# A transformer pair on one core: opening with the value rows, four groups of bias rows, re-ordered joints, and a halved 64-key level

## The chip, the cores and the metric

One Trainium2 chip, one of its cores. The time of a kernel is the device time of one execution in microseconds (us). The kernel before was run three times and is told by the median. One further execution was recorded by the hardware profiler; every duration and every wait below comes from that one.

## The reference

256 tokens of width 1024 pass through three layers, all in float32: two layers of a first block (neighbourhood attention, then differential attention; each followed by a gated FFN with a convolution and by a gated addition), and one layer of a second block (SwiGLU, a mixer of a gated linear recurrence and causal attention, SwiGLU, a gated addition).

```python
def first_block(x, p, norm_g, ...):
    for i in range(DEPTH):                       # DEPTH = 2
        h = rms_norm(x, g[0])
        if i % N_MIXERS == 0:
            m = neighborhood_attention(h, na_w_qkv[j], na_rpb[j], na_w_o[j])
        else:
            m = diff_attention(h, da_w_qkv[j], da_lambda[j], da_subln_g[j], da_w_o[j], t5_table, lambda_init)
        x = x + rms_norm(m, g[1])
        f = conv_glu_ffn(rms_norm(x, g[2]), ffn_w_in[i], ffn_conv_w[i], ffn_conv_b[i], ffn_w_out[i])
        x = x + rms_norm(f, g[3])
        gate = jax.nn.sigmoid(rms_norm(x, g[4]) @ ple_w_gate[i])
        x = x + gate * (p[i] @ ple_w_proj[i])
    return x

def hgrn2_chunkwise(q, log_f, k, v):             # the recurrence of the mixer
    ...
        diff = b[:, :, :, None, :] - b[:, :, None, :, :]
        decay = jnp.exp(jnp.where(causal, diff, -jnp.inf))
        scores = jnp.einsum('bhtd,bhsd,bhtsd->bhts', q_c, k_c, decay)
```

## The kernel before

**Products.** Every weight matrix comes in as slabs of 128 partitions x 2048 float32 (1 MB). SP issues their DMAs into three buffers `raw`. ACT (`feed`, L729) copies a slab into the first part `w_hi`, VectorE (DVE, `feed`, L1314) subtracts it and keeps the rest as `w_lo`; both have a ring of five. The activations are split in the same way into `hT_hi` and `hT_lo`. A product is three matmuls (`product3`, L2012 to L2014): high by high, low by high, high by low. `hi_done` and `lo_done` count slabs, `used` counts slabs that TensorE (PE) is through with.

**Tiles and phases.** The tokens stand in two tiles of 128. Phases run in order: 0 neighbourhood attention, 1 FFN, 2 gated addition, 3 differential attention, 4 FFN, 5 gated addition, 6 SwiGLU, 7 the mixer, and so on. At the start of a phase each tile is normalised (`normed`, L1353), turned by PE (`turn_x`, L2069), and split in eight steps (`tile_parts`): ACT makes the high part of a 128x128 block (L748), DVE the low part (L1336), and two blocks share a bank, so the two engines alternate. The blocks come in the order `BLOCKS` or that of `split_order`.

**Order.** Nothing is scheduled at run time: each engine runs a list written out by hand (`attention0`, `attention3`, `ffn`, ..., once for each engine), and semaphores tie the lists together. `BANK_ORDER`, `COLUMN_SLABS` and `VALUE_SLABS` say in which order the two attentions' banks and slabs come. In attention, `half_columns` makes queries and keys, `value_rows(ph, half, kh, t)` the values, `unit_scores`, `unit_turn` and `unit_values` the scores, the turned weights and the outputs of a pair of heads, `output_turn` and `output_piece` the product with the output matrix.

**The opening.** PE has only small work until the first tile has been turned and split; `keep_busy(n)` fills that time with n matmuls on the identity whose result nobody reads. `first_columns` then makes the first two column groups for both tiles. GpSimd (POOL) casts slab 0's high part (L613), ACT those from slab 1 on. The relative bias rows (16 DMAs, `load_rpb`) are issued by SP between slab 2 and slab 3.

**The levels.** The recurrence's scores are made in one piece per power of two (`level(i)`, L2541). Level 0 is the 64-key one: of each 128x128 product only the quarter of later queries by earlier keys is wanted, and `copy_predicated` with the mask `lmask` copies it into `A`, which POOL has cleared.

```python
            turn_x(0, 0)
            keep_busy(8)
            for ph, kind in enumerate(PHASES):
                if kind in ("na", "da"):
                    if ph == 0:
                        turn_x(0, 1)
                        keep_busy(2)
                        attention0()
```

## Time and profile before

| | |
|---|---|
| runs | 1200.01, 1202.32, 1201.87 us; median 1201.87 us |
| profiled execution | 1200.78 us |
| its span (first to last recorded instruction) | 1199.0 us |
| mean granted clock of PE | 0.998 of full speed |
| PE busy / DVE / ACT / POOL | 1182.8 / 935.4 / 665.6 / 144.5 us |
| DMA | 215.84 MB, 180 GB/s on average |

The span leaves out what lies around the recorded instructions: 1.8 us in this execution. An engine's busy time counts no waits. In a timeline a row such as `13.43 6.32 PE L2181 MATMUL work<-hT_both,w_hi ... x32 [1.22 <-DVE hT_both L1336]` is 32 matmuls of line 2181 that start at 13.43 us and last 6.32 us in all, after PE stood idle for 1.22 us; what ended the idle time was DVE's write of `hT_both` in line 1336. `PEclk` is the clock granted to PE as a share of full speed (2.4 GHz).

### The profile page before, as it was taken

How to read it: one execution, taken by the hardware profiler on the slowest of the kernel's cores; microseconds unless marked ns; L12 is line 12 of the kernel's file. 1: busy time of each engine (PE TensorE's matmuls, PEld its weight loads, DVE VectorE, ACT ScalarE, POOL GpSimd, SP SyncE). 2: the span in 40 equal slices, each digit the busy share in tenths (PEclk: the TensorE clock that was granted, in tenths of full speed). 3: DMA queues.
4: the chain of work that ended last, by engine and by line, in shares of the span. 5: the costliest groups of instructions: out<-in, count | busy, mean ns of one | idle time of the engine just before them, and what ended most of it. 6: DMA issues, size and time to landing. Idle time of an engine off the chain costs nothing.

```text
span 1199.0 us, 17804 instructions
## 1 busy us (share of the span) xinstructions
PE 1182.8 (99%) x6935; PEld 1032.4 (86%) x6935; DVE 935.4 (78%) x1268; ACT 665.6 (56%) x1058; POOL 144.5 (12%) x271
## 2 busy tenths in 40 slices
PE   8999999999999999999999999999999999999997
PEld 8898988888889988888888988888898888888886
DVE  6767898988876679998888898766776968766765
ACT  5765654444776776544446845444586654444445
POOL 5300510000300112000002100000206520000002
PEclk9999999999999999999999999999999999999999
DMA  7947386555545356565554575566455146566540
GB/s 243 269 146 237 135 270 207 180 189 167 187 148 171 107 175 198 184 209 193 176 192 157 187 245 177 185 201 198 135 193 176 36 167 214 177 207 194 192 141 36
DMA packets 151641, 215.84 MB, mean 180 GB/s; under 512 B 6971, under 2 KB 116925, under 8 KB 151557
## 3 DMA queue, kind: packets, MB, share of 16 engines
q1 hardware_dynamic: 148092, 207.46, 52.9%
q0 software_dynamic: 1760, 3.94, 1.2%
q10 hardware_dynamic: 1704, 3.28, 0.8%
q8 instruction: 56, 0.92, 0.3%
q14 instruction: 29, 0.23, 0.1%
HBM read 213.60 MB, written 1.06 MB: 179 GB/s over the span
## 4 chain that ended last, share of the span: by engine, by line
PE 93%; DVE 4%; ACT 2%; issue 1%; POOL 0%; DMA 0%; POOLq 0%; ACTq 0%; DVEq 0%
PE work L2424 24%; PE work L2427 13%; PE acc L2012 10%; PE acc L2013 10%; PE acc L2014 10%; PE work L2012 5%; PE work L2013 5%; PE work L2014 5%; PE work L2413 1%; PE work L2034 1%; PE work L2401 1%; DVE w_lo L1314 1%; PE work L2415 1%; PE work L2541 1%; PE acc L2069 1%
## 5 line engine op out<-in xcount | busy, mean ns | idle before, releaser
L1314 DVE TENSOR_TENSOR w_lo<-raw,w_hi 128x2048 fp32r<-128x2048 f32 (+1 forms) x194 | 440.3, 2276 | 55.2 <-ACT w_hi L729 55.2
L729 ACT ACTIVATE w_hi<-raw 128x2048 fp32r<-128x2048 f32 (+2 forms) x193 | 365.4, 1899 | 71.6 <-PE work L2427 60.1
L2424 PE MATMUL work<-hT_both,w_hi 128*128 128x512 f32 x1280 | 318.8, 391 | 0.0
L2424 PEld LDWEIGHTS work<-hT_both,w_hi 128*128 128x128 f32 x1280 | 234.8, 188 | 45.1
L2427 PEld LDWEIGHTS work<-hT_both,w_lo 128*128 128x128 f32 x1280 | 174.6, 190 | 12.5
L2427 PE MATMUL work<-hT_both,w_lo 128*128 128x256 f32 x1280 | 178.5, 282 | 0.0
L2012 PE MATMUL acc<-w_hi,aux_hi 128*128 128x512 f32 x400 | 157.9, 395 | 0.0
L2013 PE MATMUL acc<-w_lo,aux_hi 128*128 128x512 f32 x400 | 156.7, 392 | 0.0
L2014 PE MATMUL acc<-w_hi,aux_lo 128*128 128x512 f32 x400 | 155.8, 389 | 0.0
L1099 ACT ACTIVATE aux_hi<-Z 128x256 fp32r<-128x256 f32 x88 | 36.9, 419 | 195.7 <-DVE Z L1738 107.7
L1709 DVE TENSOR_REDUCE Z<-work 128x256 f32<-128x512 f32 x88 | 60.6, 689 | 90.1 <-PE work L2427 88.4
L2014 PEld LDWEIGHTS acc<-w_hi,aux_lo 128*128 128x128 f32 x400 | 75.1, 188 | 16.5
L2012 PEld LDWEIGHTS acc<-w_hi,aux_hi 128*128 128x128 f32 x400 | 75.5, 189 | 13.7
L2013 PEld LDWEIGHTS acc<-w_lo,aux_hi 128*128 128x128 f32 x400 | 75.5, 189 | 12.1
L594 POOL TENSOR_SCALAR ms<-ssq 128x1 f32<-128x1 f32 x26 | 18.8, 723 | 528.6 <-ACT xn L745 443.7
L2012 PE MATMUL work<-hT_both,w_hi 128*128 128x256 f32 x272 | 78.2, 287 | 0.0
L2013 PE MATMUL work<-hT_both,w_hi 128*128 128x256 f32 x272 | 76.9, 283 | 0.0
L2014 PE MATMUL work<-hT_both,w_lo 128*128 128x256 f32 x272 | 76.9, 283 | 0.0
L874 ACT ACTIVATE Z<-work 128x512 f32<-128x512 f32 (+1 forms) x84 | 41.5, 509 | 48.4 <-PE work L2014 35.5
L2012 PE MATMUL acc<-w_hi,hT_both 128*128 128x512 f32 (+1 forms) x184 | 67.7, 368 | 0.6 <-DVE hT_both L1336 0.6
L2014 PE MATMUL acc<-w_hi,hT_both 128*128 128x512 f32 (+1 forms) x184 | 66.6, 362 | 0.0
L2013 PE MATMUL acc<-w_lo,hT_both 128*128 128x512 f32 (+1 forms) x184 | 66.5, 362 | 0.0
(280 smaller groups left out, 1758.7 us busy)
## 6 DMA issues: line engine op xcount, KB each, us to landing
raw<-in_ffn_w_in SPq DMA_DIRECT2D x44, 1024.0 KB, 5.2
raw<-in_ffn_w_out SPq DMA_DIRECT2D x22, 1024.0 KB, 5.1
raw<-in_w_gate SPq DMA_DIRECT2D x22, 1024.0 KB, 5.3
raw<-in_w_up SPq DMA_DIRECT2D x22, 1024.0 KB, 5.3
raw<-in_w_down SPq DMA_DIRECT2D x22, 1024.0 KB, 5.0
raw<-in_na_w_qkv SPq DMA_DIRECT2D x12, 1024.0 KB, 7.8
raw<-in_da_w_qkv SPq DMA_DIRECT2D x12, 1024.0 KB, 5.2
raw<-in_ple_w_gate SPq DMA_DIRECT2D x8, 1024.0 KB, 5.2
```

Of the source, the lines that this page charges most:

```text
L594: link(pool.tensor_scalar(ms[:, c + p:c + p + 1], ssq[:, c + p:c + p + 1], so_far, None, ALU.add))
L729: act.activation(w_hi[:, n % RING, 0:size], raw[:, n % RAW, 0:size], ACT.Copy).then_inc(hi_done, 1)
L874: act.activation(dst, src, func).then_inc(bank_free[g % WORK], 1)
L1099: act.activation(aux_hi[:, c % 2, :], hid32[:, c % 2, :], ACT.Copy).then_inc(hid_hi_done, 1)
L1314: dve.tensor_tensor(w_lo[:, n % RING, 0:size], raw[:, n % RAW, 0:size], w_hi[:, n % RING, 0:size].bitcast(F32), ALU.subtract).then_inc(lo_ ...
L1709: dve.tensor_reduce(src, bank(g).rearrange("p (e s) -> p s e", e=2), AX.X, ALU.add)\
L2012: pe.matmul(dst, stationary[0], moving[0], start=first, stop=False)
L2013: pe.matmul(dst, stationary[0], moving[1], start=False, stop=False)
L2014: return pe.matmul(dst, stationary[1], moving[0], start=False, stop=last)
L2034: ins = pe.transpose(b[0:width, i * P:i * P + rows], v, ident[0:rows, 0:rows])
L2424: pe.matmul(b.rearrange("p (e s) -> p e s", e=2), v[0][:, k, cols(c % 2)], hT_both[:, k, :, :], start=k == 0, stop=False)
L2427: ins = pe.matmul(b[:, 0:S], v[1][:, k, cols(c % 2)], hT_hi[:, k, :], start=False, stop=k == KT - 1)
```

## The change

1. **Opening.** The first work on weights is the value rows of half 0, tile 0, not two column groups for both tiles (`first_rows` for `first_columns`). Its two slabs (0 and 1) come as four half slabs of 512 KB with a semaphore each, sent between the two tiles of x; ACT makes the high parts of halves 0 and 3, POOL those of 1 and 2, DVE all the low parts. The second tile is turned in the middle of that work, and both `keep_busy` calls behind the first tile are gone. ACT's small transfers (the lambdas, the positions, the T5 table, the gains `gb`) are issued behind its high parts and no longer at the start. The column groups follow from slab 2, and the orders of `attention0` on PE, ACT and DVE follow suit. Slab counts of `hi_done` start at slab 2 (`FIRST`).
2. **Bias rows.** `load_rpb` issues its 16 DMAs in four groups of four, ahead of slabs 3, 4, 5 and 6; the tap rows come ahead of slab 6.
3. **Joints.** The last weights of phase 0 are normalised (`normalised(7)`) before two turned outputs and a slab on DVE. At the start of phase 3 the splits of the first tile are no longer ahead of the five pieces `add_gated(2, ...)` but among them. At the end of `attention3` a unit is turned before the one before it is multiplied, the last four heads' sums of squares are one event and precede ACT's copies, and `output_turn(3, 1)` comes before the last quarter of an output piece. At the start of phase 7 the latents are taken in the order in which the splits come (`first_latents`).
4. **Level 0.** It multiplies 64 keys by 64 queries, and DVE copies the result plainly into `A`; `A` moves and is cleared earlier, `lmask` has one level less, and DVE takes `gather(0)` before `output7(2)`.

```diff
-COLUMN_SLABS = {0: [0, 1, 4, 5, 8, 9, 10, 11], 3: [2, 3, 4, 5, 8, 9, 10, 11]}
-VALUE_SLABS = {0: [2, 6], 3: [0, 6]}
+COLUMN_SLABS = {0: [2, 3, 4, 5, 8, 9, 10, 11], 3: [2, 3, 4, 5, 8, 9, 10, 11]}
+VALUE_SLABS = {0: [0, 6], 3: [0, 6]}
...
+            def value_half(i):
+                src = w["na_w_qkv"][0][:, 2 * D:2 * D + 512].rearrange("(b a p) n -> p a b n", b=2, p=P)
+                sp.dma_start(weight_half(raw, i).rearrange("p (b n) -> p b n", b=2), src[:, i, :, :])\
+                    .then_inc(half_landed[i], 16)
...
+                value_half(t)
+            value_half(2)
+            value_half(3)
             for n, (src, k, c, _) in enumerate(slabs):
+                if n < FIRST:
+                    continue
                 if n == RAW:
                     early_rows(sp)
-                    load_rpb(sp, 0, rpb_loaded)
+                if n in range(RAW, RAW + 4):
+                    load_rpb(sp, 0, rpb_loaded, n - RAW)
+                if n == RAW + 3:
                     tap_rows(sp)
...
+            powers("pre0.0")
+            for i in (1, 2):
+                pool.wait_ge(half_landed[i], 16)
+                pool.tensor_copy(weight_half(w_hi, i), weight_half(raw, i)).then_inc(pool_half_hi, 1)
             powers("pre0.1")
-            pool.wait_ge(landed[0], 16)
-            pool.tensor_copy(w_hi[:, 0, :], raw[:, 0, :]).then_inc(hi_done, 1)
...
-                    evacuated(pool, G["T7.3"])
+                    evacuated(pool, G["T7.0"])
                     pool.memset(A[:, 0:8, :], 0.0).then_inc(a_cleared, 1)
...
+            pre(0, 0)
+            high_half(0)
+            pre(0, 1, (0,))
+            evacuated(act, G["vec"])
+            tile_parts(0, 0, range(4))
+            pre(0, 1, (1,))
+            tile_parts(0, 0, range(4, 8))
+            high_half(3)
...
+            fed[0] = FIRST
+            feed(3)
             tile_parts(0, 1)
-            act.wait_ge(hi_done, 1)
-            fed[0] = 1
-            feed(3)
+            values_out(0, 0, 0)
+            feed(4)
+            values_out(0, 0, 1)
...
-                    tile_parts(3, 0)
+                    tile_parts(3, 0, range(4))
                     add_gated(2, 2)
                     add_gated(2, 3)
+                    tile_parts(3, 0, range(4, 6))
                     add_gated(2, 4)
+                    tile_parts(3, 0, range(6, 8))
                     normed(3, 1)
...
                 normalised(6)
+                normalised(7)
                 turned_output(4)
                 turned_output(5)
-                feed(b + 16)
-                normalised(7)
...
+                        if i == 0:
+                            dve.tensor_copy(A[0:64, 4 * q:4 * q + 4, 64:P], bank(g, 4)[0:64, :, 64:P])\
+                                .then_inc(bank_free[g % WORK], 1)
+                            continue
...
+            def first_rows(t, kh):
+                g = G[f"v0.0.{t}"]
+                b = open_bank(pe, g) if kh == 0 else work[:, g % WORK, :]
+                for i in range(4):
+                    k, half = BLOCKS[4 * kh + i], 2 * kh + i // 2
+                    if t == 0 and i % 2 == 0:
+                        if half in (1, 2):
+                            pe.wait_ge(pool_half_hi, half)
+                        else:
+                            pe.wait_ge(act_half_hi, 1 + half // 3)
+                    split_done(pe, 0, t, k)
+                    for part in (hT_hi, hT_lo):
+                        pe.matmul(b, part[:, k, cols(t)], w_hi[:, kh, cols(i, 512)],
+                                  start=kh == 0 and i == 0 and part is hT_hi, stop=False)
+                if t == 0 and kh == 1:
+                    turn_x(0, 1)
+                for i in range(4):
+                    if t == 0 and i % 2 == 0:
+                        pe.wait_ge(lo_done if i else half_lo, kh + 1)
+                    ins = pe.matmul(b, hT_hi[:, BLOCKS[4 * kh + i], cols(t)], w_lo[:, kh, cols(i, 512)],
+                                    start=False, stop=kh == 1 and i == 3)
...
-                unit_values(3, 4)
+                unit_turn(3, 5)
                 unit_scores(3, 6)
                 unit_scores(3, 7)
-                unit_turn(3, 5)
+                unit_values(3, 4)
                 unit_values(3, 5)
...
-                output_piece(3, 0, 1, 1)
+                output_piece(3, 0, 1, 1, range(3))
                 output_turn(3, 1)
+                output_piece(3, 0, 1, 1, range(3, 4))
...
+                def first_latents(part):
+                    v = [slab(b + kh) for kh in range(2)]
+                    d = open_bank(pe, G["c0"]) if part == 0 else work[:, G["c0"] % WORK, :]
+                    for n, k in enumerate(BLOCKS[4 * part:4 * part + 4]):
+                        split_done(pe, 7, 0, k)
...
+                ks, qs = (slice(0, 64), slice(64, P)) if i == 0 else (slice(0, P), slice(0, P))
...
-            keep_busy(8)
...
-                        turn_x(0, 1)
-                        keep_busy(2)
```

PE in the opening before, from the turning of the first tile (`turn_x`, L2069) on. L2081 is `keep_busy`, L2181 and L2186 are `first_columns`.

```order
L2069 MATMUL acc<-ident,xn 128x128 [waits xn_ready]
L2069 MATMUL acc<-ident,xn 128x128 x3
L2081 MATMUL work<-ident 128x128 x8
L2069 MATMUL acc<-ident,xn 128x128 [waits xn_ready]
L2069 MATMUL acc<-ident,xn 128x128 x3
L2069 MATMUL acc<-ident,xn 128x128 [waits xn_ready]
L2069 MATMUL acc<-ident,xn 128x128 x3
L2081 MATMUL work<-ident 128x128 x2
L2181 MATMUL work<-hT_both,w_hi 128x256 [waits part_ready,hi_done]
```

The same place in the changed kernel, from its first work on weights on; L2244 is the high part of `first_rows`, L2251 its low part, L2129 `turn_x` (numbers of the changed file).

```order
L2244 MATMUL work<-w_hi,hT_both 128x512 [waits part_ready,pool_half_hi]
L2244 MATMUL work<-w_hi,hT_both 128x512
L2244 MATMUL work<-w_hi,hT_both 128x512 [waits part_ready]
L2244 MATMUL work<-w_hi,hT_both 128x512
L2244 MATMUL work<-w_hi,hT_both 128x512 [waits part_ready,act_half_hi]
L2244 MATMUL work<-w_hi,hT_both 128x512
L2244 MATMUL work<-w_hi,hT_both 128x512 [waits part_ready]
L2244 MATMUL work<-w_hi,hT_both 128x512
L2129 MATMUL acc<-ident,xn 128x128 [waits xn_ready]
L2129 MATMUL acc<-ident,xn 128x128 x3
L2129 MATMUL acc<-ident,xn 128x128 [waits xn_ready]
L2129 MATMUL acc<-ident,xn 128x128 x3
```

The second tile's turning now stands behind sixteen matmuls that wait for splits and for the high parts of the weights; there are no fillers left around it.

DVE at the start of phase 3 before: the eight low splits of the first tile (L1336), the pieces of `add_gated` (L1391 and L1392), then the two halves of the second tile's normalisation (L1353).

```order
L1336 SCALAR_TENSOR_TENSOR hT_both<-acc,vecT,hT_both 128x128 [waits part_hi] x8
L1391 TENSOR_TENSOR xn<-xn,Z 128x512 [waits sig_done]
L1392 TENSOR_TENSOR x<-x,xn 128x512 [waits dve_chain]
L1391 TENSOR_TENSOR xn<-xn,Z 128x256 [waits sig_done]
L1392 TENSOR_TENSOR x<-x,xn 128x256 [waits dve_chain]
L1391 TENSOR_TENSOR xn<-xn,Z 128x256 [waits sig_done]
L1392 TENSOR_TENSOR x<-x,xn 128x256 [waits dve_chain]
L1353 TENSOR_SCALAR xn<-x,rstd 128x512 [waits rstd_done]
```

The same place in the changed kernel (L1379 is the low split, L1434 and L1435 `add_gated`, L1396 the normalisation).

```order
L1379 SCALAR_TENSOR_TENSOR hT_both<-acc,vecT,hT_both 128x128 [waits part_hi] x4
L1434 TENSOR_TENSOR xn<-xn,Z 128x512 [waits sig_done]
L1435 TENSOR_TENSOR x<-x,xn 128x512 [waits dve_chain]
L1434 TENSOR_TENSOR xn<-xn,Z 128x256 [waits sig_done]
L1435 TENSOR_TENSOR x<-x,xn 128x256 [waits dve_chain]
L1379 SCALAR_TENSOR_TENSOR hT_both<-acc,vecT,hT_both 128x128 [waits part_hi] x2
L1434 TENSOR_TENSOR xn<-xn,Z 128x256 [waits sig_done]
L1435 TENSOR_TENSOR x<-x,xn 128x256 [waits dve_chain]
L1379 SCALAR_TENSOR_TENSOR hT_both<-acc,vecT,hT_both 128x128 [waits part_hi] x2
L1396 TENSOR_SCALAR xn<-x,rstd 128x512 [waits rstd_done]
```

Splits 5 to 8 moved behind two and three of the pieces of `add_gated`.

PE at the end of `attention3` before: `unit_values(3, 4)` (L2236), the scores of units 6 and 7 (L2202), `unit_turn(3, 5)` (L2034), `unit_values(3, 5)`.

```order
L2236 MATMUL work<-Z 128x128 [waits bank_free0,bank_free2]
L2236 MATMUL work<-Z 128x128 x3
L2202 MATMUL acc<-Z 128x256 [waits s_free,bank_free3,bank_free1]
L2202 MATMUL acc<-Z 128x256 x3
L2202 MATMUL acc<-Z 128x256 [waits s_free,bank_free1,bank_free2]
L2202 MATMUL acc<-Z 128x256 x3
L2034 MATMUL work<-ident,Z 128x128 [waits bank_free3,w_ready]
L2034 MATMUL work<-ident,Z 128x128 x3
L2236 MATMUL work<-Z 128x128 [waits bank_free3,bank_free0]
L2236 MATMUL work<-Z 128x128 x3
```

The same place in the changed kernel (L2094 turning, L2270 scores, L2304 values).

```order
L2094 MATMUL work<-ident,Z 128x128 [waits bank_free3,w_ready]
L2094 MATMUL work<-ident,Z 128x128 x3
L2270 MATMUL acc<-Z 128x256 [waits s_free,bank_free3,bank_free1]
L2270 MATMUL acc<-Z 128x256 x3
L2270 MATMUL acc<-Z 128x256 [waits s_free,bank_free1,bank_free2]
L2270 MATMUL acc<-Z 128x256 x3
L2304 MATMUL work<-Z 128x128 [waits bank_free0,bank_free2]
L2304 MATMUL work<-Z 128x128 x3
L2304 MATMUL work<-Z 128x128 [waits bank_free3,bank_free0]
L2304 MATMUL work<-Z 128x128 x3
```

The turning of unit 5 moved ahead of the scores, and the values of unit 4 behind them.

## Rows read from the trace of the kernel before

**Rows 1.** The page, part 1: busy time, share of the span, instructions.

```profile
PE 1182.8 (99%) x6935; PEld 1032.4 (86%) x6935; DVE 935.4 (78%) x1268; ACT 665.6 (56%) x1058; POOL 144.5 (12%) x271
```

**Rows 2.** Waits of the PE: who is waited for, us in total, times, longest.

```profile
PE acc L2069 <- DVE xn L1353: 1.8, 2, 1.1
PE work L2012 <- DVE hT_both L1336: 1.0, 2, 0.5
PE work L2034 <- DVE Z L1547: 1.0, 1, 1.0
PE work L2236 <- ACT Z L874: 0.8, 1, 0.8
PE work L2541 <- DVE Z L1828: 0.7, 1, 0.7
```

**Rows 3.** Timeline of the PE, opening: start us, us, instruction, count, idle before.

```profile
13.43 6.32 PE L2181 MATMUL work<-hT_both,w_hi 128*128 128x256 f32 x32 [1.22 <-DVE hT_both L1336]
...
27.14 0.28 PE L2014 MATMUL work<-hT_both,w_lo 128*128 128x256 f32 x1
...
30.02 0.50 PE L2012 MATMUL work<-w_hi,hT_both 128*128 128x512 f32 x1
...
41.33 0.39 PE L2014 MATMUL work<-w_hi,hT_both 128*128 128x512 f32 x1
```

**Rows 4.** Windows of the opening: PE, PEld, DVE, ACT, POOL busy, PEclk, DMA share, GB/s.

```profile
15.00:16.00 1.00, 1.00 (x5) 0.77 (x6) 0.82 (x4) 1.00 (x3) 0.00 (x0) 0.74 1.07 402
...
18.00:19.00 1.00, 1.00 (x6) 1.00 (x6) 1.00 (x2) 1.00 (x1) 0.86 (x2) 0.55 0.71 172
```

**Rows 5.** Timelines of ACT, DVE and POOL in the opening.

```profile
4.99 0.63 ACT L745 ACTIVATE xn<-x 128x512 f32<-128x512 f32 x1 [2.26 <-DMA x<-in_x]
...
17.96 1.92 ACT L729 ACTIVATE w_hi<-raw 128x2048 fp32r<-128x2048 f32 x1 [0.64 <-DMA raw<-in_na_w_qkv]
...
10.84 0.61 DVE L1336 SCALAR_TENSOR_TENSOR hT_both<-acc,vecT,hT_both 128x128 fp32r<-128x128 f32 x2 [0.18 <-ACT hT_both L748]
...
11.63 0.61 DVE L1336 SCALAR_TENSOR_TENSOR hT_both<-acc,vecT,hT_both 128x128 fp32r<-128x128 f32 x2 [0.18 <-ACT hT_both L748]
...
9.70 2.20 POOL L613 CAST w_hi<-raw 128x2048 fp32r<-128x2048 f32 x1 [0.55 <-DMA raw<-in_na_w_qkv]
```

**Rows 6.** Timeline of the DVE at the last neighbourhood joint.

```profile
103.69 2.28 DVE L1314 TENSOR_TENSOR w_lo<-raw,w_hi 128x2048 fp32r<-128x2048 f32 x1
```

**Rows 7.** Timelines of DVE and PE at the start of phase 3.

```profile
341.96 0.61 DVE L1336 SCALAR_TENSOR_TENSOR hT_both<-acc,vecT,hT_both 128x128 fp32r<-128x128 f32 x2 [0.18 <-ACT hT_both L748]
...
343.27 0.68 DVE L1391 TENSOR_TENSOR xn<-xn,Z 128x512 f32<-128x512 f32 x1
...
345.85 0.42 DVE L1392 TENSOR_TENSOR x<-x,xn 128x256 f32<-128x256 f32 x1
...
343.14 0.39 PE L2012 MATMUL work<-w_hi,hT_both 128*128 128x512 f32 x1
```

**Rows 8.** Timelines of ACT, POOL and DVE at the end of phase 3.

```profile
429.46 0.60 ACT L874 ACTIVATE Z<-work 128x512 f32<-128x512 f32 x1 [1.49 <-PE work L2034]
...
440.88 1.34 POOL L602 TENSOR_SCALAR ms<-ssq 128x2 f32<-128x2 f32 x1 [7.33 <-ACT work L900]
...
444.09 0.17 DVE L1559 TENSOR_TENSOR grow<-rstd,rinv 128x8 f32<-128x8 f32 x1 [1.92 <-POOL rstd L603]
```

**Rows 9.** Timelines of DVE and POOL at the start of the mixer.

```profile
862.42 2.28 DVE L1314 TENSOR_TENSOR w_lo<-raw,w_hi 128x2048 fp32r<-128x2048 f32 x1
...
862.44 2.35 POOL L594 TENSOR_SCALAR ms<-ssq 128x1 f32<-128x1 f32 x1 [184.06 <-ACT xn L745]
```

**Rows 10.** Timelines of PE, ACT and POOL at the levels of the mixer.

```profile
927.26 1.96 PE L2541 MATMUL work<-Z 128*128 128x128 f32 x16
...
930.03 0.62 ACT L1162 ACTIVATE Z<-Z 128x512 f32<-128x512 f32 x1
...
930.19 0.95 POOL L695 MEMSET Z<- 128x1024 f32 x1 [5.14 <-ACT pts L874]
```

172 lines of the change are left out of this document (93 added, 79 removed).

## The prediction, as it was put on record

> **What bounds the kernel now.** I read the page first: PE is busy for 1182.8 us of a span of 1199.0 [rows 1]. A change that leaves the number of products alone can win only what PE stands idle, some 16 us, or what it spends on work that nobody needs or at a lower clock. So I went to PE's waits, grouped by who is waited for [rows 2]. Each row there is a joint: turning a tile waits for its normalisation (1.8 in two places, 1.1 the longer), first products wait for splits (1.0 in two), turned weights of one unit (1.0), values of one unit (0.8), a level (0.7). The diff touches all of these places. The timelines [rows 3, 5 to 10] then show what stands before each. The sums are made against the profiled execution's 1200.78 us (span and 1.8 around it); the median of the runs is 1.09 above it.
>
> **Opening.** Before, the first product on weights starts at 13.43 after 1.22 idle, and the last of the 96 of 256 columns starts at 27.14 [rows 3]. Their full-rate pitch is 0.12 (the last 48 follow each other evenly at it), so they are worth 11.5 us, and the opening's own loss is 27.26 - 11.5 = 15.8 us. Part of it is the clock: 0.74 in the window from 15 and 0.55 in that from 18 [rows 4] mean the lower of the two levels (1.2 GHz) for about 0.52 + 2 + 0.9 = 3.4 us, a loss of 1.7.
>
> The changed opening does 48 products of 512 columns first. Their pitch is (41.33 - 30.02 - 0.35 for a turning between them) / 47 = 0.233 [rows 3], so they are worth 11.2 us. I lay them out:
> - x lands at 4.99 [rows 5]. At about 400 GB/s [rows 4] a transfer of 512 KB takes 1.3 to 1.5, so the halves of slabs 0 and 1 with the second x between them land from 6.5 to 12.0, and slab 2 near 15.
> - A half's high part is half of 1.92 on ACT or of 2.20 on POOL [rows 5], its low part half of 2.28 on DVE [rows 6].
> - Splits go at 0.39 a step (10.84 to 11.63 for two) [rows 5]. The first is ready at about 10, as before. DVE puts one low half (1.15) between the fourth and the fifth, so the eighth comes at 14.3 and not at 13.2.
> - ACT's high part of half 3 follows its own splits: 15.2. So PE's last high products of tile 0 end at about 15.6, the second tile is turned until 16.5, the low halves 2 and 3 are ready at 17.7, and tile 1 can start at about 18.3, because ACT puts slab 2's high part (1.92) before its splits.
> - From there 24 products of 0.233 take 5.6: the end is 23.9 at full rate. PE has idled in several pieces before it, so 3.4 us at the lower level may well fall here: 25.6. I take 25.1, nearer to the second, since the clock did fall in the like stretch before.
>
> The loss becomes 25.1 - 11.2 = 13.9: a gain of **1.85** (3.1 at full rate; -0.3 if each of the POOL casts loses its place to DVE for 1.1, since the low halves and half 3 then come 2.2 later). Later work in the opening (slab 2's and 3's low parts, lambdas, the rotary angles) I find just ahead of PE.
>
> One rule speaks against this opening. POOL took 2.35 for a one-column operation in the very time in which DVE's low part ran for 2.28 [rows 9]; in the opening POOL's casts and DVE's low halves would run beside each other. The Trainium skill, "SBUF — State Buffer", section "SBUF: two separate sides", says that a VectorE operation with two inputs in SBUF and a GpSimd operation that reads SBUF take a lock, whoever is first, for the whole instruction, and that the other blocks fully. The row agrees with it. By the rows alone, a cast of 1.1 beside a low half of 1.15 costs the later of the two up to 1.15; the plan has POOL on half 2 while DVE is on half 1, once. That is inside the bounds above.
>
> **Bias rows in four groups.** They free slab 3's issue. SP issued it behind the 16; now four are ahead of it. Slab 2 landed so late that ACT waited 0.64 for it [rows 5], so transfers do matter here; but slabs beyond 3 are ahead of need. Nothing is added for it, since PE's next wait after the opening is for other engines. If slab 3's low part were late, PE would wait up to 1 (in the range).
>
> **Last joint of phase 0.** PE waited 1.0 for DVE's weights of unit 7 [rows 2], which stood behind a slab's low part of 2.28 [rows 6] and two turned outputs. Now they stand ahead. **+0.96** (at least 0.9). The slab's low part is later by half a microsecond, and PE's next product from it is some ten away.
>
> **Start of phase 3.** Here I find a loss. Before, DVE did eight splits, then six operations of `add_gated` from 343.27 to 346.27, and PE's third block of the value rows started at 343.14 [rows 7]. Now four splits end at about 341.8 (one pair before the row at 341.96). The 512-wide piece (1.4) and the first 256-wide one (0.8) end at 343.9, the fifth split at 344.2: PE, due at 343.14, stands for 1.0. The next piece and pair follow: the seventh split at 345.6, PE due at 344.15 + 0.7 = 344.85, another 0.7. In return the second tile's normalisation is 0.75 earlier and the wait of 1.1 at its turning [rows 2] goes. **-0.6**. Bounds: -0.3, and -1.7 if the clock falls in this stretch.
>
> **End of phase 3.** The turned weights of unit 5 reached Z by ACT at 429.46, after a wait for PE of 1.49, and PE then waited 0.8 for them [rows 2, 8]. Turned before the scores (2 us of PE work), they are there: **+0.84**. At the last output turning DVE waited 1.92 for POOL's rstd, whose first operation, on two columns, took 1.34 [rows 8]. The sums now come before ACT's copies, in one event, and a quarter of an output piece lies behind the turning as cover. The wait of 0.57 there shrinks to little: **+0.4** (0 to 0.6).
>
> **Start of the mixer.** PE waited 0.5 for splits [rows 2] and, in the row of latents before, had to have seven of the eight, since it took blocks in number order and they come in another. In the order of arrival it needs four before `turn_x(7, 1)`. The shown wait and about 0.4 hidden in its predecessors go: **+0.85** (0.5 to 1).
>
> **Levels.** Sixteen products of 128x128 took 1.96 [rows 10]; 64x64 ones take about 1.0, but the turned weights behind them wait for ACT's exponentials, so the row gains 0.1. `A` was cleared by POOL at 930.19 to 931.14 [rows 10] and DVE's first gathering waited for it and for masks; level 1 then stood 0.7 late at PE [rows 2]. `A` is now cleared before and the gathering comes before `output7(2)`: **+0.75** in all (0 to 0.9).
>
> **Sum.** 1.85 + 0.96 - 0.6 + 0.84 + 0.4 + 0.85 + 0.75 = 5.05. The profiled execution's 1200.78 becomes 1195.7, the median 1201.87 becomes **1196.8**. From no change a measurement of this kernel can tell about 0.2%, 2.4 us.
>
> **Rivals.**
> 1. *Forecast*: each joint gives what its row shows, 3.6 to 6.8 in all: 1195.1 to 1198.3. Chance 0.55.
> 2. *The clock takes it back.* Tile 1's rows at the lower level throughout and both stalls of phase 3 in one stretch that lowers the clock there as in [rows 4]: 5.05 less 0.5 (opening) less 1.1 (phase 3), and less up to 1.5 of waits at joints that appear behind the removed ones: gain 1.5 to 3.5, 1198.4 to 1200.4. For it: PE now idles in more and longer pieces at 10 to 18 us than before, with no fillers. Chance 0.22.
> 3. *More.* The opening stays at full rate (3.1), phase 3's stall is hidden since splits 5 to 8 are taken later by PE than I have them (0): 6.9 or more, 1195.0 or less. Chance 0.1.
> 4. *No change.* The opening gives nothing, because POOL's casts and DVE's low halves exclude each other each time (-0.3), and phase 3 loses 1.7: 5.05 - 2.15 - 1.1 = 1.8, less what the joints hand on: 1200 to 1202. Chance 0.08.
> 5. *Slower.* ACT's high part of slab 2 stands before the splits of tile 1. If slab 2 lands late, PE has nothing else: each microsecond past about 15 costs one. Before, it landed at 17.96 [rows 5] behind gains of 512 KB that are now sent later; landing there again would cost about 2.7 and leave a gain of 2.3. It decides from about 20 (no gain left), and gives 1204 or more from 22. Small transfers in front of it (four groups now) are behind it in SP's list, so this is unlikely. Chance 0.05.
>
> **Range.** Cases 1 and 2 hold 0.77. The low end takes half of case 3: 1194.6; the high end reaches to most of case 2: 1199.9. Faster by over 0.2% (below 1199.5): cases 1 and 3 and most of 2, 0.82. Within 0.2%: the rest of 2 and case 4, 0.13. Slower: 0.05.
>
> **What would show it.** PE's last value row of tile 1 at about 25 us (15.8 - 13.9 gained), with PEclk low somewhere between 15 and 22; no wait of PE near 107, 430 and 862 us (less the gain until then); two waits of PE for `hT_both` inside the first value rows of phase 3, none at its `turn_x`; the first product of level 1 without a wait. I am wrong if slab 2's high part starts after 17 us, if the waits only move to the next joint, or if PE waits in phase 3 for more than 2 us.

## The result and the profile after

The changed kernel takes 1193.93 us (median of 6 executions, 1193.54 to 1194.33). On the same chip the kernel before has a median of 1201.80 (6 executions, 1200.01 to 1202.84): a ratio of 0.9936, 95% interval 0.9926 to 0.9947. That is 7.9 us faster where 5.1 were forecast, and lies below the range. The profiled execution took 1193.79 with a span of 1191.9, against 1200.78 and 1199.0: 7.0 us by its own time. So of the miss of 2.9 us, 1.9 are terms of the sum, and 1.0 is what I added for the median.

The page, part 1, of the changed kernel: PE is as full as in [rows 1] and still the bound; the page can't show what changed.

```profile
PE 1179.1 (99%) x6915; PEld 1028.1 (86%) x6915; DVE 933.1 (78%) x1270; ACT 665.0 (56%) x1059; POOL 139.0 (12%) x265
```

PE's waits by who is waited for (us in total, times, longest). Of the five rows of [rows 2] two are left. The turning's wait for its normalisation is 0.4 in all, at the second tile of the opening. The row for `hT_both` is 1.8: the two new waits inside phase 3's value rows (0.94 and 0.35), and the 0.50 behind the turning that was there before. The waits for Z of 1.0, 0.8 and 0.7 are gone.

```profile
PE work L2072 <- DVE hT_both L1379: 1.8, 3, 0.9
PE work L2141 <- POOL ident L597: 1.6, 1, 1.6
PE work L2251 <- DVE w_lo L1988: 0.8, 2, 0.4
PE work L2244 <- DVE hT_both L1379: 0.8, 1, 0.8
PE acc L2129 <- DVE xn L1396: 0.4, 1, 0.4
PE work L2299 <- issue: 0.2, 1, 0.2
PE work L2094 <- ACT Z L1096: 0.2, 1, 0.2
```

The timeline of PE in the opening, which answers to [rows 3]: 48 products of 512 columns between 9.98 and 24.20 instead of 96 of 256 between 13.43 and 27.26.

```profile
9.98 2.09 PE L2244 MATMUL work<-w_hi,hT_both 128*128 128x512 f32 x8 [0.78 <-DVE hT_both L1379]
11.90 1.08 PE L2251 MATMUL work<-w_lo,hT_both 128*128 128x512 f32 x4
12.96 2.17 PE L2244 MATMUL work<-w_hi,hT_both 128*128 128x512 f32 x8
15.52 1.09 PE L2129 MATMUL acc<-ident,xn 128*128 128x128 f32 x8 [0.38 <-DVE xn L1396]
17.04 0.73 PE L2251 MATMUL work<-w_lo,hT_both 128*128 128x512 f32 x2 [0.43 <-DVE w_lo L1988]
18.17 0.73 PE L2251 MATMUL work<-w_lo,hT_both 128*128 128x512 f32 x2 [0.40 <-DVE w_lo L1988]
18.74 1.99 PE L2244 MATMUL work<-w_hi,hT_both 128*128 128x512 f32 x8
...
23.29 1.07 PE L2251 MATMUL work<-w_lo,hT_both 128*128 128x512 f32 x4
24.20 0.28 PE L2072 MATMUL work<-hT_both,w_hi 128*128 128x256 f32 x1
```

And the window of the changed kernel for the place where [rows 4] have PE's clock at 0.74 to 0.5 (the numbers are PE, PEld, DVE, ACT, POOL busy, PEclk, DMA share, GB/s). PEclk is 1.00: PE did less here, 2.79 of 4.00 us, at 2.4 GHz.

```profile
15.00:19.00 4.00, 2.79 (x15) 1.85 (x15) 3.82 (x7) 3.01 (x5) 1.35 (x11) 1.00 1.00 248
```

Where the 7.1 us of span came from is read from the starts of the same PE instructions in both traces:

| place | before | after | ahead | gained since the row above | forecast |
|---|---|---|---|---|---|
| scores of the third unit, phase 0 | 55.26 | 51.77 | 3.49 | 3.49 | 1.85 |
| first turning of phase 1 | 123.99 | 119.37 | 4.62 | 1.13 | 0.96 |
| first tile's turning, phase 3 | 337.94 | 333.41 | 4.53 | -0.09 | 0 |
| second tile's turning, phase 3 | 348.50 | 344.50 | 4.00 | -0.53 | -0.6 |
| first turning of phase 4 | 456.48 | 450.75 | 5.73 | 1.73 | 1.24 |
| turned weights before level 0 | 926.93 | 920.63 | 6.30 | 0.57 | 0.85 |
| third level | 939.81 | 932.70 | 7.11 | 0.81 | 0.75 |

### The profile page after: what moved, and what is told of

The parts are those of the page before. It is cut to its first block, busy times and chain, and to the rows that moved or that the text cites. A ratio compares the mean times of both kernels' runs of the same rounds, so it can differ in the third digit from the quotient of the medians.

```text
span 1191.9 us, 17766 instructions
## 1 busy us (share of the span) xinstructions
PE 1179.1 (99%) x6915; PEld 1028.1 (86%) x6915; DVE 933.1 (78%) x1270; ACT 665.0 (56%) x1059; POOL 139.0 (12%) x265
## 3 DMA queue, kind: packets, MB, share of 16 engines
q10 hardware_dynamic: 1704, 3.28, 0.9%
## 4 chain that ended last, share of the span: by engine, by line
PE 93%; DVE 3%; ACT 1%; DMA 1%; issue 1%; POOL 0%; SPq 0%; POOLq 0%; ACTq 0%; DVEq 0%
PE work L2491 25%; PE work L2494 13%; PE acc L2072 10%; PE acc L2073 10%; PE acc L2074 10%; PE work L2072 5%; PE work L2073 5%; PE work L2074 5%; PE work L2094 1%; PE work L2480 1%; PE work L2468 1%; DVE w_lo L1357 1%; PE work L2482 1%; PE work L2619 1%; PE acc L2129 1%; PE acc L2270 1%
## 5 line engine op out<-in xcount | busy, mean ns | idle before, releaser
L752 ACT ACTIVATE w_hi<-raw 128x2048 fp32r<-128x2048 f32 (+1 forms) x192 | 363.5, 1899 | 69.0 <-PE work L2494 59.4
L2494 PE MATMUL work<-hT_both,w_lo 128*128 128x256 f32 x1280 | 178.5, 282 | 0.0
L2072 PE MATMUL work<-hT_both,w_hi 128*128 128x256 f32 x288 | 82.8, 287 | 0.0
L2073 PE MATMUL work<-hT_both,w_hi 128*128 128x256 f32 x288 | 81.4, 283 | 0.0
L2074 PE MATMUL work<-hT_both,w_lo 128*128 128x256 f32 x288 | 81.4, 283 | 0.0
```

Source lines behind the costliest of these rows:

```text
L752: act.activation(w_hi[:, n % RING, 0:size], raw[:, n % RAW, 0:size], ACT.Copy).then_inc(hi_done, 1)
L2072: pe.matmul(dst, stationary[0], moving[0], start=first, stop=False)
L2073: pe.matmul(dst, stationary[0], moving[1], start=False, stop=False)
L2074: return pe.matmul(dst, stationary[1], moving[0], start=False, stop=last)
L2494: ins = pe.matmul(b[:, 0:S], v[1][:, k, cols(c % 2)], hT_hi[:, k, :], start=False, stop=k == KT - 1)
```

## The experiments

The changed kernel's own median (1193.93) was measured apart from those of the variants, and the kernel before, measured beside each of the four series, had medians of 1200.51 to 1201.89. So differences of medians to the changed kernel hold to about 1 us. A span is one execution and varies too: in the profiles with the new opening and its four groups the scores of the third unit start anywhere from 51.49 to 52.85 us (51.77 in the changed kernel's own). What an edit is worth is therefore read between two places of one trace, where that can be done.

### The opening by itself

The changed kernel with every joint behind phase 0, `normalised(7)` and the levels put back.

```diff
-                    tile_parts(3, 0, range(4))
+                    tile_parts(3, 0)
...
-                first_latents(0)
+                latents(0, 0)
...
-                    evacuated(pool, G["T7.0"])
+                    evacuated(pool, G["T7.3"])
```

> The changed opening, its orders in phase 0 and its four groups of bias rows alone; every joint behind and the levels as before. Theory A (the trace of the changed kernel: its part of phase 0 stands 3.5 us ahead of the kernel before at the scores of the third unit): span 3.3 to 3.7 us below the kernel before's 1199.0, PE's clock at full rate from 5 to 24 us, last value row of the second tile near 24.2. Rival B (the opening is worth the 1.85 that the prediction gave it and the rest came from elsewhere): span 1197.0 to 1197.3. In repeated executions A gives a median 3.5 to 4.5 below that of the kernel before, B 1.5 to 2.5.

Measured: span 1195.3, 3.7 below; median 1197.75 against 1200.51 (ratio 0.9976, 0.9966 to 0.9986). Clock 1.00 throughout. Theory A holds in the trace, where the scores of the third unit start at 51.64 and the first product behind the value rows at 24.07. B is refuted there. By the medians the opening is worth 2.8 (1.7 to 4.1 by the interval), which is neither A's 3.5 to 4.5 nor B's 1.5 to 2.5.

### Fillers in the kernel before

```diff
-                        keep_busy(2)
+                        keep_busy(14)
```

> The kernel before with 14 instead of 2 filler products behind the turning of the second tile, so that PE is not idle for the 1.22 us before its first product on weights. Theory A1 (the idle piece at 12.2 to 13.4 us is what precedes the fall of the clock at 15 us): the clock stays at 2.4 GHz and the span falls by 1.5 to 1.8 us. Rival A2 (the clock falls with any stretch in which PE has only small products and waits, fillers included): the clock is at 1.2 GHz for about 3.4 us again, and the span is within 0.3 us of the kernel before.

Measured: span 1204.5, median 1203.21, **slower** (ratio 1.002, 1.001 to 1.003). Both expectations missed the time. The windows show that the fillers did keep the clock where [rows 4] have it down; then it fell at 58:

```profile
15.00:19.00 4.00, 3.97 (x31) 3.60 (x31) 3.47 (x8) 3.68 (x8) 0.07 (x1) 1.00 0.86 260
...
58.00:65.00 7.00, 7.00 (x42) 4.91 (x39) 5.44 (x7) 4.33 (x17) 0.00 (x0) 0.51 0.51 162
```

What happened between is in the timelines of ACT and of PE. ACT waited 4.60 for a slab, PE 1.94, by the order of the lists for the banks that ACT was to empty behind it ("issue" is what the profile writes where no semaphore event names the releaser), and the clock fell after that wait. The mean of 0.51 over 7 us at 58 is two falls' worth of 1.2 GHz, 3.4 us lost.

```profile
55.39 1.91 ACT L729 ACTIVATE w_hi<-raw 128x2048 fp32r<-128x2048 f32 x1 [4.60 <-DMA raw<-in_na_w_qkv]
```

```profile
57.67 0.57 PE L2199 MATMUL acc<-Z 64*128 64x128 f32 x5 [1.94 <-issue]
```

The same DMA was late in the kernel before too: ACT waited 3.04 for it, and PE stood 0.4. A second profile of the same edit:

> The kernel before with 14 fillers once more. Theory A1 and C together (the fillers keep the clock in the opening; the gain is then lost at the slab that lands late): full clock from 12 to 28 us, and a wait before the scores near 55 us of 1 to 2.5 us, as in the first run. If the clock falls in the opening this time, the first run's full clock was chance.

Measured: full clock from 12 to 28 again, ACT waiting 5.33 for the slab, PE 2.7, the clock at 1.2 GHz for 3.4 us from 58; span 1202.1. Both parts hold. Two things keep this run from showing more. The fillers take time themselves: PE's first product on weights starts at 14.58 and not at 13.43, which spends 1.15 of the 1.7 that the clock gives back. And the slab did not only meet a faster PE. SP issued it at 47.11 in the kernel before, 47.96 in the first and 46.32 in the second profile with fillers, and ACT took it up 5.9, 7.4 and 8.2 us later. The transfer itself was slower, while POOL issued 16 further bias transfers of its own (41.7 to 51.2 in the kernel before). What slowed it stays open.

### All bias rows ahead of slab 3

```diff
-                if n in range(RAW, RAW + 4):
-                    load_rpb(sp, 0, rpb_loaded, n - RAW)
+                if n == RAW:
+                    load_rpb(sp, 0, rpb_loaded)
```

> The changed kernel with all 16 bias transfers ahead of slab 3, as before. Theory C (phase 0 is short of slabs for its first 60 us because SP issues slab 3 so late; the four groups are what lets the faster opening keep its gain): ACT waits over 3 us for a slab somewhere between 25 and 55 us, PE has a new wait of 1 to 5 us there, and the span grows by 2 to 6 us from 1191.9. Rival D (my prediction's view: the groups bring nothing, slabs beyond 3 are ahead of need): span within 0.5 of 1191.9.

Measured: span 1196.5, median 1198.37 against 1193.93. ACT waits 6.37 for slab 3, PE 2.60 for its low part, and the clock falls right behind:

```profile
28.65 1.91 ACT L752 ACTIVATE w_hi<-raw 128x2048 fp32r<-128x2048 f32 x1 [6.37 <-DMA raw<-in_na_w_qkv]
```

```profile
32.95 0.38 PE L2072 MATMUL work<-hT_both,w_hi 128*128 128x256 f32 x1 [2.60 <-DVE w_lo L1357]
```

```profile
33.00:38.00 5.00, 5.00 (x29) 5.00 (x30) 4.10 (x5) 4.60 (x7) 0.00 (x0) 0.66 0.94 294
```

PE's first turning of phase 1 starts at 123.9, as before the change (123.99), and not at 119.4, although the last joint of phase 0 (1.1) is still in. The scores of the third unit start at 56.37, against 55.26 before the change and 51.77 with the groups. So theory C holds, and more than that: without the four groups the new opening is worth nothing. Of the 4.6 us given back 2.60 are PE's wait and about 1.7 the fall of the clock behind it. SP issues slab 3 at 23.12 in this run; in the changed kernel it issues it at 13.08 and slab 4 at 18.15, with four bias transfers (3.28 us of issuing) between them, and ACT's waits for slabs are 1.44, 0.98 and 0.78.

```profile
13.08 0.54 SPq L577 DMA_DIRECT2D raw<-in_na_w_qkv  x1
13.67 3.28 SPq L540 DMA_DIRECT2D Z<-in_na_rpb  x4
18.15 0.39 SPq L577 DMA_DIRECT2D raw<-in_na_w_qkv  x1
```

```profile
15.31 1.92 ACT L752 ACTIVATE w_hi<-raw 128x2048 fp32r<-128x2048 f32 x1 [1.44 <-DMA raw<-in_na_w_qkv]
...
22.82 1.92 ACT L752 ACTIVATE w_hi<-raw 128x2048 fp32r<-128x2048 f32 x1 [0.98 <-DMA raw<-in_na_w_qkv]
...
47.36 1.92 ACT L752 ACTIVATE w_hi<-raw 128x2048 fp32r<-128x2048 f32 x1 [0.78 <-DMA raw<-in_na_w_qkv]
```

### The start of phase 3

In the order of before:

```diff
-                    tile_parts(3, 0, range(4))
+                    tile_parts(3, 0)
                     add_gated(2, 2)
                     add_gated(2, 3)
-                    tile_parts(3, 0, range(4, 6))
                     add_gated(2, 4)
-                    tile_parts(3, 0, range(6, 8))
```

> The changed kernel with the start of phase 3 in the order of before (eight splits, then the pieces of the gated addition). Theory (the new order costs 0.5 to 0.6 us, two new waits of 0.94 and 0.35 against the wait of 1.1 at the turning): span 1191.3 to 1191.5 against 1191.9, one wait of 1.1 at the turning. Rival (what is read as a loss there is hidden or paid elsewhere): span within 0.2 of 1191.9.

Measured: median 1193.81 (1192.94 to 1195.27), no different from the changed kernel's; the profiled one took 1195.27. In it PE's two turnings are 10.5 us apart, not 11.1, so the 0.6 is there. But the two waits lie close together, and the clock fell behind them:

```profile
344.65 1.09 PE L2124 MATMUL acc<-ident,xn 128*128 128x128 f32 x8 [1.13 <-DVE xn L1393]
...
346.25 0.47 PE L2067 MATMUL work<-w_hi,hT_both 128*128 128x512 f32 x1 [0.50 <-DVE hT_both L1376]
```

```profile
346.00:351.00 5.00, 4.75 (x14) 3.75 (x15) 4.65 (x9) 4.79 (x10) 0.00 (x0) 0.66 0.00 0
```

The fall costs 1.4 in this execution (107.7 us from the second turning to phase 4, 106.3 in the changed kernel); another 0.8 of its span was lost in the opening. The other four executions lie within 1 us (1192.94 to 1193.90), so nothing says that they had a fall. Seven profiles have the order of before at this place (the kernel before three times, twice with fillers, the opening by itself, and this one), and one of the seven shows the fall; none of the eight with the new order does. That is too few to say that the new order prevents it. A third order takes seven splits, the gated addition, and the eighth (on DVE as shown, on ACT likewise):

```diff
-                    tile_parts(3, 0, range(4))
+                    tile_parts(3, 0, range(7))
                     add_gated(2, 2)
                     add_gated(2, 3)
-                    tile_parts(3, 0, range(4, 6))
                     add_gated(2, 4)
-                    tile_parts(3, 0, range(6, 8))
+                    tile_parts(3, 0, range(7, 8))
```

> The changed kernel with another start of phase 3: seven splits of the first tile, then all pieces of the gated addition, then the eighth split, on DVE and ACT. By the traces the blocks that PE needs are then there in time, and the chain of the second tile is one split (0.3) earlier than in the order of before. Theory (the changed order's loss is its two waits of 0.94 and 0.35): no wait in the value rows, about 0.8 at the turning and 0.5 behind it, span 1191.0 to 1191.3 where the clock holds. Rival (a wait of about a microsecond at the turning and 0.5 behind it, close together, let the clock fall as in the run with the old order): 1.5 us more, about 1192.7, in some executions; the spread of the executions is then over 1.5 us.

Measured: span 1191.4, median 1193.27 (1193.07 to 1194.39). PE's waits at the turning (its longest 0.8) and behind it (0.5) are 1.3 against 1.79 in the changed kernel, and none is left in the value rows; the clock held in the profiled execution. The two turnings are 10.28 us apart, where the changed kernel has 11.09 and the order of before 10.53: 0.8 better at this place. The opening of this execution was 0.3 slower, so the span shows less.

```profile
PE acc L2127 <- DVE xn L1395: 1.2, 2, 0.8
PE work L2070 <- DVE hT_both L1378: 0.5, 1, 0.5
```

The median is 0.66 below the changed kernel's, which two medians of different series can't tell apart; the gain is shown by the trace alone.

### The other places

The last joint of phase 0:

```diff
-                normalised(7)
                 turned_output(4)
                 turned_output(5)
+                feed(b + 16)
+                normalised(7)
```

> The changed kernel with the last weights of phase 0 normalised behind the slab's low part again. Theory (this wait of PE is paid in full): PE waits 0.9 to 1.0 for Z by DVE near 103 us, span 1192.8 to 1193.0. Rival (with the faster opening something else, as the banks, ends the wait there): span within 0.3 of 1191.9.

Measured: PE waits 1.0 for Z by DVE, span 1193.2 (+1.3), median 1195.20 (+1.3). From the scores of the third unit to phase 1 it takes 68.8 us, 67.6 in the changed kernel: +1.2, and the rest of the 1.3 was lost in the opening already. Paid in full.

The end of phase 3, the order of the units and the heads' sums together:

```diff
-                unit_turn(3, 5)
+                unit_values(3, 4)
                 unit_scores(3, 6)
                 unit_scores(3, 7)
-                unit_values(3, 4)
+                unit_turn(3, 5)
                 unit_values(3, 5)
...
-                head_sums(3, 6)
-                head_sums(3, 7)
-                head_out(3, 6)
-                head_out(3, 7)
+                head_squares(3, 6)
+                head_squares(3, 7)
```

> The changed kernel with the end of attention3 as before: unit 4's values ahead of the scores and unit 5's turning behind them, sums of squares in two events and interleaved with the copies, output turning behind the whole output piece. The traces put 1.7 us on this place, the prediction had 1.24. Span 1193.4 to 1193.8 by the traces, 1193.1 by the prediction; waits of PE of about 0.8 for Z by ACT and 0.6 for hT_both by DVE come back.

Measured: span 1195.0 (+3.1), median 1195.86 (+1.9). From the second turning of phase 3 to the first of phase 4 it takes 108.0, the changed kernel 106.3: +1.7, as the traces had it. A further 1.1 of this span was lost in phase 0 already, with a wait of 0.5 of PE for the tap rows' DMA; the edit doesn't reach that far back, so I take it for a chance of this execution.

The heads' part alone:

> The changed kernel with the sums of squares of the last four heads and the output turning as before, the order of the units as changed. It tells the two parts of the 1.7 us at the end of phase 3 apart: 0.6 to 0.7 by the traces (span 1192.5 to 1192.6), 0.4 by the prediction (1192.3); POOL's first operation on the last sums takes over 1 us again.

```diff
-                output_piece(3, 0, 1, 1, range(3))
+                output_piece(3, 0, 1, 1)
                 output_turn(3, 1)
-                output_piece(3, 0, 1, 1, range(3, 4))
```

Measured: span 1192.6 (+0.7), median 1195.08 (+1.2), PE waits 0.6 for `hT_both` again and POOL's first operation takes 1.39. From the second turning to phase 4 it takes 107.0. So the heads are worth 0.7 to 0.8, and the order of the units the other 1.0 of the 1.7.

The mixer, latents and levels:

```diff
-                first_latents(0)
+                latents(0, 0)
...
-                                ins = pe.matmul(d[ks, cols(2 * h + t)][:, qs], k[:, 2 * j + h, cols(t)][:, ks],
-                                                q[:, 2 * j + h, cols(t)][:, qs], start=True, stop=True)
+                                ins = pe.matmul(d[:, cols(2 * h + t)], k[:, 2 * j + h, cols(t)], q[:, 2 * j + h, cols(t)],
+                                                start=True, stop=True)
```

> The changed kernel with the mixer as before: latents in number order, level 0 of 128x128, the later clearing and gathering. The traces put 0.56 on the latents and 0.81 on the levels, the prediction 0.85 and 0.75. Span 1193.2 to 1193.4 by the traces, 1193.5 by the prediction; waits of PE of 0.5 for splits and 0.7 at level 1 come back.

Measured: span 1193.4 (+1.5), median 1195.61 (+1.7), both waits back. It adds up with the traces' 1.38 to 0.1.

### POOL's part in the opening

```diff
             for i in (1, 2):
+                if i == 2:
+                    powers("pre0.1")
                 pool.wait_ge(half_landed[i], 16)
                 pool.tensor_copy(weight_half(w_hi, i), weight_half(raw, i)).then_inc(pool_half_hi, 1)
-            powers("pre0.1")
```

> The changed kernel with one swap on POOL: the second tile's rstd ahead of the cast of half 2. In the changed kernel that cast takes 1.97 us, beside DVE's low half of 1.21, against 1.04 for the cast of half 1, and the second tile's normalisation, the low halves 2 and 3 and the tile's splits follow it. Theory E (the cast is held up by the low half, and the chain behind it sets PE's start on tile 1): the cast takes 1.1 or less, PE waits about 0.4 more for it at 13, but tile 1's rows start 0.5 to 0.9 earlier than 18.74; span 1191.0 to 1191.4. Rival F (ACT's high part of slab 2, which lands at 15.3, sets the start of tile 1 anyway): span within 0.2 of 1191.9.

In the changed kernel POOL's two casts (first fence, and DVE's low half 1 in the second):

```profile
9.58 1.04 POOL L635 CAST w_hi<-raw 128x1024 fp32r<-128x1024 f32 x1 [2.06 <-DMA raw<-in_na_w_qkv]
10.94 1.97 POOL L635 CAST w_hi<-raw 128x1024 fp32r<-128x1024 f32 x1 [0.32 <-DMA raw<-in_na_w_qkv]
```

```profile
10.79 1.21 DVE L1988 TENSOR_TENSOR w_lo<-raw,w_hi 128x1024 fp32r<-128x1024 f32 x1
```

With the swap the cast takes 1.03, but now DVE's normalisation, which meets it, takes 2.47 for the two halves and not 1.56 (in the kernel before 0.88):

```profile
12.94 1.03 POOL L637 CAST w_hi<-raw 128x1024 fp32r<-128x1024 f32 x1
```

```profile
13.10 2.47 DVE L1397 TENSOR_SCALAR xn<-x,rstd 128x512 f32<-128x512 f32 x2
```

```profile
14.03 2.13 PE L2245 MATMUL work<-w_hi,hT_both 128*128 128x512 f32 x8 [1.20 <-POOL w_hi L637]
...
18.46 1.99 PE L2245 MATMUL work<-w_hi,hT_both 128*128 128x512 f32 x8
```

PE starts on tile 1 at 18.46, 0.28 earlier, and 0.18 of that was there before the weights came (first product at 9.80, not 9.98). Span 1191.5, median 1193.49. The end of the value rows, 23.91, is hardly apart from the 23.99 to 24.64 of the profiles without the swap, so no gain is shown. Theory E fails at the decisive point: the exclusion moved from one pair of operations to the next. F is nearer, without being shown: the wait for the low half is still there (0.4).

> The two edits together: POOL's rstd before its second cast, and seven splits before the gated addition. If both gains hold and add, span 1190.6 to 1190.9 and a median near 1192.7; if the clock falls in phase 3, 1192.2 in those executions.

Measured: span 1191.6, median 1193.38. The turnings of phase 3 are 10.29 us apart, so that gain came again (0.8). In the opening PE waited 1.3 for POOL's cast, and the scores of the third unit start at 52.29, 0.5 later than in the changed kernel: the swap brought nothing here.

### Fewer fillers in the changed kernel

```diff
-            keep_busy(5)
             turn_x(0, 0)
```

> The changed kernel without the five filler products ahead of the turning of the first tile (PE idle from about 6.4 to 8.1 us instead). If idle pieces of PE ahead of the dense work precede the fall (A1), the clock falls within the first 24 us and the span grows by 1.2 to 1.8 us, to about 1193.4. If not (A2), the span stays within 0.3 us of 1191.9.

Measured: span 1192.2, median 1193.97 against 1193.93, clock 1.00 up to 60 us. PE waited 1.34 for the turning and 0.23 ahead of its first product on weights, without a fall. So "an idle piece ahead of the dense work" is not a sufficient cause; the fillers of the run above removed a fall, and this run created none.

### The kernel before, twice more

> The kernel before, profiled anew. Its executions fall into two groups, about 1199.6 to 1200.3 and 1201.4 to 1203.0, and its one trace (1200.78) has the clock at 1.2 GHz for 3.4 us in the opening. Theory G (falls of the clock at one or two places make the groups; the changed kernel's lie within 0.8 us because it has none): a profile of about 1200 or less has one fall at most and none of 3.4 us besides, one of about 1202 has a fall behind the opening as well. Rival H (late slabs make the groups): the clock is the same in both, and the wait before the scores near 55 us differs by a microsecond or two.

> The kernel before once more, for the same question: by G its time and the stretches with a lower clock go together, by H its time and the wait near 55 us.

Measured: 1201.85 and 1201.68, spans 1200.1 and 1199.9; in both the clock was at 1.2 GHz for 3.4 us around 15 to 19, as in the first trace, and nowhere else, and the wait near 55 us was 0.3. **Neither G nor H.** What differs between them and the first trace stands at 9.4 us. In the first trace DVE's second normalisation began at 9.26 and its two halves took 0.88; POOL's cast came in at 9.70 [rows 5], when the second half was running:

```profile
9.26 0.88 DVE L1353 TENSOR_SCALAR xn<-x,rstd 128x512 f32<-128x512 f32 x2 [0.92 <-POOL rstd L599]
```

In the second one slab 0 landed 0.27 earlier:

```profile
9.43 2.13 POOL L613 CAST w_hi<-raw 128x2048 fp32r<-128x2048 f32 x1 [0.22 <-DMA raw<-in_na_w_qkv]
```

```profile
9.33 2.52 DVE L1353 TENSOR_SCALAR xn<-x,rstd 128x512 f32<-128x512 f32 x2 [0.92 <-POOL rstd L599]
```

```profile
11.90 0.65 PE L2069 MATMUL acc<-ident,xn 128*128 128x128 f32 x4 [0.51 <-DVE xn L1353]
```

The second half of the normalisation waited for the whole cast; PE's turning waited 0.51 in the middle and its first product on weights for 2.1 instead of 1.22. This costs about a microsecond: the scores of the third unit start at 56.40 and 56.09, not at 55.26. The two profiles with fillers have one case each: 2.52 for the two halves in the first, 0.88 in the second. It does not explain the groups by itself, since they lie 1.8 us apart and no profile fell into the lower one (1199.6 to 1200.3).

## Why the prediction was wrong

**The opening, +1.85: mis-sized; 3.49.** The hand-made layout was right to 0.5 us: the first product at 9.98 (10), slab 2's high part at 15.31 (15), tile 1's rows at 18.74 (18.3), the end at 24.20 (23.9 at full rate). Two steps failed. The first: "3.4 us at the lower level may well fall here: 25.6. I take 25.1". The clock stayed at 2.4 GHz up to 30 us in every profile of the changed opening, so 0.9 too much was charged. I carried a fall over from the kernel before, where it followed a wait of 1.22; in the changed opening PE's waits are 0.78, 0.38, 0.43 and 0.40. The shorter waits are hardly the reason: other profiles of the same opening have a first wait of 1.05, 1.20 or 1.26 at 10 us, and their clock held too. Why it held stays open. The second: I ended the comparison at the last value row. Behind it the kernel before had the late slab: PE's wait of 0.38 at 55.26 went as well. The remaining 0.35 I can only place between 24 and 55 us. By medians the opening is worth 2.8 by itself (1.7 to 4.1).

**"Nothing is added for it": wrong in what it rests on.** No term of the sum was wrong by it, but the view was: "slabs beyond 3 are ahead of need" is refuted by the run with all bias rows at once, which gives back 4.6 us. The stretch behind the opening is short of slabs. The gain of the opening and the four groups can't be told apart as two terms: the opening needs the groups. What the groups would bring to the kernel before, without the new opening, was not run; PE's only wait there between 14 and 60 us is the 0.38. That rival "Slower" named slab 2 as the late transfer; the critical one was slab 3.

**The exclusion of POOL and DVE.** Rival 4 and the bound of -0.3 let both casts lose 1.1. One of them did (1.97 against 1.04): it began 0.15 behind the low half of 1.21 and ended 0.9 late. The trace agrees with the rule of the Trainium skill ("SBUF — State Buffer", "SBUF: two separate sides") that the later of two such operations is blocked for the whole of the first. At PE the chain behind that cast is worth at most the wait of 0.38 for the second tile's turning. That a cast also holds up a normalisation in the kernel before, in some of its executions, I had not seen.

**The median, +1.1: wrong.** I took the distance of the median from the profiled execution as something the kernel would keep. In the changed kernel the median is 0.14 above the profiled execution, and that is 1.0 of the miss. In the kernel before, the first profile escaped the encounter at 9.4 us and two later ones did not; they took 0.9 and 1.1 us longer, which is the size of the distance. That the encounter is what separates the median from that profile is likely and not shown, since the other executions have no trace.

**The last joint of phase 0, +0.96:** 1.13 by the traces, 1.2 by the run that undoes it. Right.

**The start of phase 3, -0.6:** the two waits were forecast at 1.0 and 0.7 and are 0.94 and 0.35; at the turning there is none, since PE itself comes late. -0.53. Right in size and mechanism. What I missed is that the loss was not needed: with seven splits ahead the stretch is 0.8 shorter, better than either order. And in the old order the clock fell once, at a cost of 1.4; the medians (1193.81 and 1193.93) don't tell the two orders apart.

```profile
339.65 0.50 PE L2072 MATMUL work<-w_hi,hT_both 128*128 128x512 f32 x1 [0.94 <-DVE hT_both L1379]
...
340.96 0.50 PE L2072 MATMUL work<-w_hi,hT_both 128*128 128x512 f32 x1 [0.35 <-DVE hT_both L1379]
...
344.50 1.03 PE L2129 MATMUL acc<-ident,xn 128*128 128x128 f32 x8
...
346.03 0.47 PE L2072 MATMUL work<-w_hi,hT_both 128*128 128x512 f32 x1 [0.50 <-DVE hT_both L1379]
```

**The end of phase 3, 0.84 + 0.4:** 1.0 and 0.7. The unit's wait of 0.84 went, and 0.2 of unequal steps around it. The turning's term was read from the wait of 0.57 alone ("shrinks to little: +0.4"), where the stretch from the turning to the next product is 1.83 before and 1.01 now:

```profile
445.04 1.26 PE L2034 MATMUL work<-ident,xn 128*128 128x128 f32 x8
...
446.87 0.47 PE L2012 MATMUL acc<-w_hi,hT_both 128*128 128x512 f32 x1 [0.57 <-DVE hT_both L1336]
```

```profile
439.29 1.26 PE L2094 MATMUL work<-ident,xn 128*128 128x128 f32 x8
...
440.30 0.48 PE L2072 MATMUL acc<-w_hi,aux_hi 128*128 128x512 f32 x1
```

The row of turnings is shown with 1.26 both times. A product that needn't wait starts 0.25 before the end that is shown for it, and the wait in the view counts only from that end. So a wait that goes gives back 0.25 more than its number here.

**The start of the mixer, +0.85: 0.57.** The wait of 0.48 is gone; of the 0.4 "hidden in its predecessors" hardly any was there. It is too much by 0.28 where the end of phase 3 is too little by 0.49: these two misses cancel in part, by luck.

**The levels, +0.75: 0.81.** Right.

**The rivals.** *More* (1195.0 or less, chance 0.1) holds the measured time. It is right in the opening at full rate and wrong in phase 3, where it gave the stall as hidden. *The clock takes it back* counted on more and longer idle pieces of PE in the opening; there were more, but the longest was 0.78 and not 1.22. The forecast's 3.6 to 6.8 misses the profiled execution's 7.0 by little and the medians' 7.9 by more. The sign was given 0.82 and came true.

## What to carry to other kernels

When an opening is made faster, look at the first time an engine waits for a transfer behind it, even where PE shows only some tenths for it or nothing (here ACT waited 2.56 for slab 3): that wait can become the bound, and small transfers queued ahead of one slab can be worth the whole gain. Don't carry a fall of the clock over to a changed order of work, nor leave it out: state the time at both levels and look at what stood ahead of it. And where a kernel's executions spread over 3 us, ask what makes them differ before adding the median's distance to a forecast.

## What the runs showed of the hardware

- Apart from the kernel's last microseconds, every fall of PE's clock in these traces was 3.4 us at 1.2 GHz, or twice that (kernel before at 15, three times; bias rows at once at 34; old order of phase 3 at 346; fillers at 58, once 3.4 and once 6.8). At half the clock 3.4 us are up to 1.7 us lost; the one at 346 cost 1.4. Each began within about 2 us of the end of a wait of PE of over 1 us (1.22, 2.1, 2.6, 1.13, 1.94, 2.7). But such a wait need not bring one: with POOL's rstd first PE waited 1.20 at 14 us, in three profiles of the changed opening 1.05 to 1.26 at 10 us, and in the kernel before 1.12 at 348.5, at full clock throughout. What decides between them stays open.
- A POOL cast of 128x2048 beside a DVE normalisation of two halves (one input, both sides in SBUF): where the cast began 0.10 to 0.19 us behind the first half, the second half waited for all of it and the two took 2.51 to 2.52 us (three profiles); where it began 0.44 or 0.69 behind, with the second half under way, they took 0.88 (two profiles). It costs the kernel about a microsecond. DVE's splits, which read PSUM, ran beside the cast at their usual 0.30 each.
